# The first two weight tiles on ScalarE's DMA queue, with x first on the sync engine's

**Trace summary.** How to read it: one execution, slowest core, us unless ns; L and a number is a source line. 1 busy time by engine, 2 the same in 40 slices (tenths; PEclk the granted TensorE clock), 3 DMA queues, 4 the chain that set the end, 5 groups by cost and what they waited for, 6 DMA issues and landing times.

```text
span 370.7 us, 5295 instructions; the slowest of 8 cores (369.0 to 370.7 us)
## 1 busy us (share of the span) xinstructions
PE 361.1 (97%) x1977; PEld 306.1 (83%) x1977; DVE 261.7 (71%) x478; ACT 202.6 (55%) x299; POOL 4.9 (1%) x17
## 2 busy tenths in 40 slices
PE   7899999999999999999999999999899999999995
PEld 6688888888978888888889888888767888888884
DVE  2699237989958878578665242428899999999872
ACT  4887144764563533264212122147859999997660
POOL 0000000000000000040000000000000000000000
PEclk9999999999999999999999999999999999999999
DMA  7998301224702421025254322238398999999951
GB/s 189 324 328 302 115 1 57 70 102 110 218 14 88 127 72 57 2 88 145 70 149 113 98 87 67 92 113 215 94 249 240 309 339 346 340 316 306 347 194 57
DMA packets 17449, 60.67 MB, mean 164 GB/s; under 512 B 2064, under 2 KB 2320, under 8 KB 17424
## 3 DMA queue, kind: packets, MB, share of 16 engines
q1 hardware_dynamic: 17136, 60.07, 52.3%
q10 hardware_dynamic: 288, 0.26, 0.3%
HBM read 59.80 MB, written 0.52 MB: 163 GB/s over the span
## 4 chain that ended last, share of the span: by engine, by line
PE 91%; DVE 3%; DMA 2%; issue 1%; ACT 1%; SPq 0%; DVEq 0%; ACTq 0%
PE ps L1389 41%; PE ps L1492 27%; PE ps L1549 6%; PE ps L1533 3%; PE ps L1590 2%; DMA w_raw<-w_main 2%; PE ps L1509 2%; PE ps L1627 2%; PE ps L1508 2%; PE ps L1647 2%; PE ps L1575 1%; PE ps L1719 1%; PE ps L1637 1%; DVE v_low L544 1%; DVE ps L1145 1%
## 5 line engine op out<-in xcount | busy, mean ns | idle before, releaser
L544 DVE TENSOR_TENSOR v_low<-v_raw,v_high 128x1024 fp32r<-128x1024 f32 x68 | 80.0, 1219 | 6.2 <-ACT v_high L772 6.0
L772 ACT ACTIVATE v_high<-v_raw 128x1024 fp32r<-128x1024 f32 x68 | 68.4, 1054 | 8.3 <-DMA v_raw<-w_main 8.2
L544 DVE TENSOR_TENSOR w_low<-w_raw,w_high 128x1024 fp32r<-128x1024 f32 (+1 forms) x32 | 36.7, 1163 | 19.4 <-ACT w_high L772 19.4
L943 ACT ACTIVATE probs<-ps,negmax 128x1024 f32<-128x1024 f32 (+2 forms) x24 | 16.9, 739 | 47.4 <-DVE negmax L1145 47.4
L1389 PE MATMUL ps<-w_high,hT_high 128*128 128x512 f32 (+2 forms) x104 | 36.7, 353 | 2.7 <-DVE w_low L544 1.7
L1389 PE MATMUL ps<-w_low,hT_high 128*128 128x512 f32 (+2 forms) x104 | 36.4, 350 | 0.0
L1389 PE MATMUL ps<-w_high,hT_low 128*128 128x512 f32 (+2 forms) x104 | 36.3, 349 | 0.0
L1492 PE MATMUL ps<-w_high,hT_high 128*128 128x512 f32 x88 | 36.2, 411 | 0.0
L1492 PE MATMUL ps<-w_low,hT_high 128*128 128x512 f32 x88 | 35.9, 408 | 0.0
L1492 PE MATMUL ps<-w_high,hT_low 128*128 128x512 f32 x88 | 35.7, 405 | 0.0
L772 ACT ACTIVATE w_high<-w_raw 128x1024 fp32r<-128x1024 f32 (+1 forms) x32 | 31.7, 1009 | 7.3 <-PE ps L1389 4.1
(11 more groups left out here) (215 smaller groups left out, 703.3 us busy)
## 6 DMA issues: line engine op xcount, KB each, us to landing
v_raw<-w_main SPq DMA_DIRECT2D x68, 512.0 KB, 11.0
w_raw<-w_main SPq DMA_DIRECT2D x28, 512.0 KB, 4.8
x_raw<-xT SPq DMA_DIRECT2D x7, 512.0 KB, 11.2
w_raw<-w_cmp SPq DMA_DIRECT2D x4, 512.0 KB, 5.9
w_raw<-w_b SPq DMA_DIRECT2D x4, 280.0 KB, 9.5
x<-x_own SPq DMA_DIRECT2D x1, 512.0 KB, 6.9
out<-x SPq DMA_DIRECT2D x2, 256.0 KB, 2.5
tree_masks<-c_tree SPq DMA_DIRECT2D x1, 448.0 KB, 3.3
```

The costliest lines, as they stand in the source:

```text
L544: eng.tensor_tensor(low[:, 0:w], raw[:, 0:w], high[:, 0:w].bitcast(F32), ALU.subtract).then_inc(split_low_done, 1)
L772: copy = lambda o, i: act.activation(o, i, ACT.Copy)
L943: ins = act.activation(probs[:, c:c + w], SCORES[:, c:c + w], ACT.Exp, bias=negmax[:, 2 * i + n:2 * i + n + 1], scale=-1.0)
```

**Timings so far.**

- time, median of 3 runs: 373.14 us (372.55 to 374.6)
- time of the profiled execution: 372.5 us
- its span, slowest core: 370.7 us (cores 369.0 to 370.7)
- TensorE matmul busy: 361.1 us (97%)
- VectorE busy: 261.7 us (71%)
- ScalarE busy: 202.6 us (55%)
- DMA, sync engine's queue (q1): 60.07 MB, 52.3% of 16 engines' span
- DMA, ScalarE's queue (q10): 0.26 MB, 0.3%
- chain that ended last: PE 91%, DVE 3%, DMA 2%

**Task.**

```python
h = rms_norm(x, attn_norm[l])
proj = h @ w_in[l]
(nq, nkc, nvc, nks, nvs, nkw, nvw, ngate, hq, hf, hi, hg) = jnp.split(proj, split_at, axis=-1)
y_nsa = rms_norm(nsa_mixer(nq, nkc, nvc, nks, nvs, nkw, nvw, ngate, ...), nsa_out_norm[l])
y_hg = hgrn2_mixer(hq, hf, hi, hg, lb_all[l], hgrn_out_norm[l])
x = x + jnp.concatenate([y_nsa, y_hg], axis=-1) @ w_out[l]
h = rms_norm(x, mlp_norm[l])
x = x + jnp.square(jax.nn.relu(h @ w_mlp_in[l])) @ w_mlp_out[l]
```

**Patch.** The first B tile and the first A tile are issued by ScalarE, with the column of gains between them; the sync engine begins with the first slice of x, and goes on with the second slice and then the second B tile. The transfers are the same in number and size.

```diff
@@ sync engine
-            load_raw(0)
             for k in range(KC):
                 if k == 0:
                     sp.dma_start(xraw[:, k, W0 * P:], xT[k][:, W0 * P:]).then_inc(x_loaded[k], 16)
                     sp.dma_start(xraw[:, k, 0:W0 * P], xT[k][:, 0:W0 * P]).then_inc(x_rest, 16)
                 else:
                     sp.dma_start(xraw[:, k, :], xT[k]).then_inc(x_loaded[k], 16)
-                if k < KC - 1:
+                if 0 < k < KC - 1:
                     load_raw(k + 1)
@@ ScalarE
+            act.dma_start(raw1[0][:, 0:2 * BWID], w_b[0]).then_inc(raw_loaded[0], 16)
             act.dma_start(cst[:, C_AG:C_AG + KC], c_small[:, C_AG:C_AG + KC]).then_inc(gain_loaded, 16)
+            act.dma_start(raw1[1][:], w_main[PAIRS["A"][0] - 4]).then_inc(raw_loaded[1], 16)
```

**Forecast.** The wait for the first A tile was taken to bound the start, with at most some 2.0 us to win (371.1). Taking its landing 0.5 us later and B delays as absorbed, it predicted 373.6 us, no change, range 371.8 to 376.8.

**After the run.** New time over old: 1.0079, so slower.

The changed kernel takes 376.68 us (median of 6 runs, 376.2 to 377.06), against 373.83 us for the kernel before beside it. The ratio is 1.0079, with an interval of 1.006 to 1.0099; it leaves out disturbed runs, one of before (395.01 us) among them. That is slower by 0.8%, about 2.9 us. The profiled execution took 377.06 us, its span is 375.3 us (cores 372.9 to 375.3). It is 4.6 us behind the profiled execution of the kernel before (372.5 us), more than the 2.9, as that one lay near the lower end of a spread of 372.55 to 374.6.

A forecast was written before the change was run, and what follows sets the result against it.

The forecast's parts named there:

- the sum: Prediction's reckoning for the first A product: A tile landing 0.5 us later, delayed first B products costing nothing, giving 373.6 us.
- a delay of the first A product carries through: After the first A product at 11.53 us, TensorE runs 35 us without a wait; moving it moves the end equally.
- the landing of the A tile: First A weights tile, issued about half a microsecond sooner beside x loads: lands 0.1 us sooner to 0.7 later, 0.5 taken.
- By turns, packet by packet: Queue sharing before the A tile lands: sync moves x's first two slices beside it, 1.86 MB in all, by 9.8 us.
- the room of the B stage: Before the first A product: the gain column behind a weight tile delays first B products, which have room before 11.53 us.
- nothing else in the change lies on that path: On the path to the first A product at 11.53 us, only the A tile's landing was taken to matter; no size given.
- The way to slower that was named: ScalarE's queue gets little beside a full sync queue: A tile lands near 13.1 us, 4 us late; kernel takes 377.1 us.

**Why the prediction was right in its range and wrong in its mechanism.**

The forecast was no change, 373.6 us, with a range of 371.8 to 376.8. The time, 376.68 us, lies just inside the range, but the kernel is slower by 0.8% (ratio 1.0079, 1.006 to 1.0099), which the forecast had given a chance of 0.32. That the time is inside the range is in part luck: of the two delays that made it, the sum had one at a fifth of its size and the other at nothing.

**The main cause.** A second queue brought no bandwidth; it put early loads side by side that had come in the order in which they are needed. In the first 9 us a core moved 194 GB/s before and 184 after, on average. So both groups of first operands landed late. First, the A tile: its split by ScalarE began at 11.76 us instead of 8.93 (means of the cores). That alone makes the first A product some 2.6 us late: with more products of zeros ahead of the first B product to keep TensorE busy, and the loads as changed, the clock stayed at 1.0, TensorE waited for the A tile, the first A product came 2.59 us later than before, and the kernel took 375.02 us (ratio 1.0046). Second, the operands of the B products (the B tile, the gain column and the first part of x): the first B product ran at 10.20 us instead of 7.07. On every core TensorE stood idle for 3.5 to 5.1 us, its clock fell to 1.2 GHz, and the B products and the zeros behind them took 5.73 us on the slowest core (3.60 + 2.13), against 11.53 - 6.48 = 5.05 before, of which 1.70 was waiting. With both, the first A product ran at 15.34 us instead of 11.30; from there on nothing changed. The two losses overlap, and either half of the move is enough. With the A tile put back on the sync engine's queue and the B tile left on ScalarE's, the A split was nearly on time, at 9.30, and the kernel still took 376.2 us (ratio 1.0082). With the B tile put back and only the A tile moved, the A tile landed sooner than before, but the first part of x beside it took 5.8 to 6.8 us instead of 3.4 to 4.6, the first B product ran at 9.23, and the kernel took 375.99 us (ratio 1.0073).

**Right: that a delay of the first A product carries through.** The prediction said that what moves the first A product moves the end by the same amount. Over the eight cores that product moved by 4.0 us on average (11.30 to 15.34) and the span by 4.0 (370.0 to 374.0).

**Right in kind, wrong in size: the landing of the A tile.** The sum took it to land 0.1 us sooner to 0.7 us later, and chose 0.5. It came 2.55 us later on the slowest core (split at 11.71 instead of 9.16). The step that failed is how the queues share. By turns, packet by packet, the sync queue was to have moved 1,024 KB, 1.05 MB, beside ScalarE's 796 KB, 0.82 MB, 1.86 MB in all by 9.8 us. By the landing at 11.67 us the trace counts 1.45 MB of the sync queue's beside 0.82 MB of ScalarE's, 2.27 MB in all. At the rates after (128 GB/s to 6.40 us, then 274) 1.86 MB were through at about 10.2 us; so, as an estimate, some 0.4 us of the miss are the rate and 1.5 us the share. The Trainium skill, "DMA: Bandwidth & Descriptors", section "Issuing engines are not separate DMA queues", says that transfers started by different engines run on the same 16 DMA engines and interleave. The trace agrees: 274 GB/s in 6.40 to 11.50 us, not more than the 288 of before.

That sharing is the reason for the late A tile, and not ScalarE's queue, was shown by holding the second slice of x and what follows until the A tile had landed. The tile then took 6.5 to 7.5 us from the same queue, instead of 9.3 to 10.9. The kernel still took 376.65 us (ratio 1.0057), as the first B product ran at 9.87 and the clock fell again.

**Wrong: the room of the B stage.** The prediction said that the gain column behind a weight tile delays the first B products, "but these have room before 11.53". They had 1.70 us of it on the slowest core, TensorE's wait in front of the first A product, and 0.2 us on the core with the least. The column took 7.4 us to land instead of 3.1, the first B product ran at 11.06 instead of 6.48, 4.58 us later, and at half clock the zeros behind the B products ended at 16.79. The order in ScalarE's queue was not the reason: with the gain column issued first, the B tile itself took 7.3 us on the slowest core, and the kernel took 377.01 us. The sum put this delay at nothing, and the clock was not in it at all, although the products of zeros ahead of the B products were there to see. That "nothing else in the change lies on that path" was therefore wrong as well.

**The way to slower that was named** was ScalarE's queue getting little beside a full sync queue, with the A tile near 13.1 us and 377.1 us in all. The direction was right, and the time was near, but by luck: the tile landed at about 11.7 us, and the rest came from the late B products and the clock.

**What stays open.** With the later x loads held and more zeros, the kernel still took 375.37 us (ratio 1.0036). The trace suggests three reasons: the B tile, the gain column and x's first slice sharing the engines with the A tile (first B product at 10.03 us), the 1.47 us of zeros behind the B products, and the late second slice of x, for which TensorE waited 0.85 us on the slowest core. None of them was tried by itself. The hold also left the engines less to do: a core moved 149 to 178 GB/s in its first 9 us, against 184 to 205 before.

**What to carry to other kernels.**

In this kernel, with the DMA engines busy, the order in one queue worked as a priority, though not a strict one: by the landing of the A tile the sync queue had moved 1.71 MB in the kernel before, while that tile and the loads ahead of it are 1,304 KB, 1.34 MB. Moving urgent loads to a second queue let loads that can wait take bandwidth beside them, and the operands of the first products landed late. Before moving one, list for each early operand which bytes will run beside it, and look at the first consumer, not only at the one that ends the chain. If TensorE is kept busy with products of zeros until data come, a later start needs more of them, or the first real products may run at half clock: here more zeros brought the first A product 1.45 us forward.

**What the runs showed of the hardware that was not expected.**

A transfer's time depended more on its company than on its queue. The 252 KB of constants on ScalarE's queue took 8.5 us beside a full sync queue, before and after, and 2.4 to 3.1 us when the sync engine held its loads.

With both queues full, the sharing was not even in bytes: on the slowest core 1.45 MB of the sync queue's passed while ScalarE's queue moved 0.82 MB. In packets it was nearly even up to 9 us: 385 of the sync queue's (0.92 MB) and 354 of ScalarE's (0.56 MB) there, and 385 to 466 against 352 to 400 over the cores. In the kernel before, ScalarE's queue moved 144 packets with 0.00 MB in that time, in which the gain column landed and the other constants did not. So that column may have taken turns from the weight tiles; no run shows this by itself.

TensorE's clock fell on all eight cores of the changed kernel's trace, which were idle for 3.5 to 5.1 us ahead of the first B product, and held on all eight in the trace of the kernel before, which were idle for 0.3 to 1.8 us at that point. At the lower level the B products of 256 columns started 0.21 us apart instead of 0.12. The kernel before may lose its clock on single cores too: in those of its executions beside the experiments that took 374.1 to 374.7 us, one to three cores have spans of 372.3 to 372.9 us at a mean clock of 0.991 to 0.995, and their other cores at most 371.2. These have no trace, so where the clock fell is not shown.
